# First stage of an eight-core trunk kernel: x tiles without a ring, first weight slot in halves, sum of squares on VectorE, angles in two parts, early table load, own tokens by DMA

## The edit

The raw tiles of x get a home each (in regions that hold the gates and c_nat later) instead of a ring. The first weight slot is loaded, rounded and split in two halves, and the second x tile is handled between them. VectorE adds the squares; GpSimd copies the own tokens of x_hi and x_lo, four tiles at a time; the own tokens of x come by a DMA of a new input before the cq slots. The mask and p are loaded at k = 4 and rounded at k = 12, the angles are computed after k = 9 and k = 11, the sines after k = 14. A small activation stands ahead of the loop on ScalarE, between two of its DMA issues. There are 22 warm-up products in place of 16. The stat products write bank 1 and not bank 0, and the cq products stand ahead of the three waits on c_nat and var_x that they followed.

```diff
--- before.py
+++ after.py
@@ -202,10 +202,14 @@
 U_ROOT = K_ROOT + PAIRS + 1
 
 K_RING = 4
-X_CHUNKS = ((0, 1), (1, 4), (4, 8), (8, 12), (12, KT))
-X_RING = 8
-X_BEFORE_SLOT = {0: (0,), 1: (1,), 2: (2,), 4: (3,), 6: (4,)}
-WARM_PRODUCTS = 16
+X_CHUNKS = ((0, 1), (1, 2), (2, 4), (4, 8), (8, 12), (12, KT))
+X_HOMES = (8, 12)
+X_BEFORE_SLOT = {1: (2,), 2: (3,), 3: (4,), 4: (5,)}
+X_OWN_BEFORE = FIRST["cq"]
+OWN_COPIES = 4
+SIDE_LOADS, SIDE_ROUNDED, SINES_AT = 4, 12, 14
+ANGLES_AT = {9: 0, 11: 1}
+WARM_PRODUCTS = 22
 
 
 def build(nc, A, out):
@@ -241,7 +245,7 @@
 
         B = overlay(
             "stage_region",
-            [("x_hi", [P, KT, T], F32R), ("x_lo", [P, KT, T], F32R), ("x_raw", [P, X_RING, T], F32),
+            [("x_hi", [P, KT, T], F32R), ("x_lo", [P, KT, T], F32R), ("x_front", [P, X_HOMES[0], T], F32),
              ("angle", [P, 4, TT * HALF], F32), ("total", [P, T], F32), ("p_raw", [P, 2, PLE_KT, TOK], F32),
              ("mask", [P, T], F32)],
             [("c_hi", [P, TT, LORA], F32R), ("c_lo", [P, TT, LORA], F32R), ("cT_hi", [P, LT, T], F32R),
@@ -265,12 +269,12 @@
              ("t_nat", [P, CHUNK], F32), ("out_sb", [P, 2, PER, OWN], F32), ("h2_sq", [P, KT, TOK], F32)],
 
             [("gap", 4 * 2 * TT * LORA), ("early_a", [P, 2, SLOT], F32), ("gap", EARLY_GAP), ("early_b", [P, 2, SLOT], F32)])
-        N = overlay("c_region", [("c_nat", [P, TT, CKV], F32)],
+        N = overlay("c_region", [("c_nat", [P, TT, CKV], F32)], [("x_back", [P, KT - X_HOMES[1], T], F32)],
                     [("oc_hi", [P, LT, GROUP * TOK], F32R), ("oc_lo", [P, LT, GROUP * TOK], F32R)])
         O = overlay("own_region", [("xo_hi", [P, KT, TOK], F32R), ("xo_lo", [P, KT, TOK], F32R)],
                     [("yT_hi", [P, KT, TOK], F32R), ("yT_lo", [P, KT, TOK], F32R)])
         x_own = sb("x_own", [P, KT, TOK])
-        gates = sb("gates", [P, D])
+        G = overlay("gates_region", [("gates", [P, D], F32)], [("x_middle", [P, X_HOMES[1] - X_HOMES[0], T], F32)])
         squares = sb("squares", [P, 2, T])
         cols = sb("cols", [P, NCOLS])
         p_hi, p_lo = sb("p_hi", [P, 2, PLE_KT, TOK], F32R), sb("p_lo", [P, 2, PLE_KT, TOK], F32R)
@@ -324,8 +328,10 @@
 
         raw_loaded = [sem(f"raw_loaded{i}") for i in range(RAW + len(EARLY))]
         last_loaded = [sem(f"last_loaded{i}") for i in range(KPS)]
+        first_loaded, first_hi, first_split = sems("first_loaded", "first_hi", "first_split")
         weights_hi, weights_split, weights_used = sems("weights_hi", "weights_split", "weights_used")
         cols_loaded, pos_loaded, mask_loaded, p_loaded = sems("cols_loaded", "pos_loaded", "mask_loaded", "p_loaded")
+        x_own_loaded = sem("x_own_loaded")
         x_loaded = [sem(f"x_loaded{i}") for i in range(len(X_CHUNKS))]
         consts_ready, consts_r = sems("consts_ready", "consts_rounded")
 
@@ -373,6 +379,12 @@
         def slot_of(stage, chunk, q):
             return SLOT_AT[(stage, chunk), q]
 
+        def x_raw(a, b):
+
+            home = sum(a >= h for h in X_HOMES)
+            first = (0,) + X_HOMES
+            return (B["x_front"], G["x_middle"], N["x_back"])[home][:, a - first[home]:b - first[home], :]
+
         def raw_slot(s):
             b, w = RAW_BUFFER[s], WIDTH[s]
             if b < RAW:
@@ -415,16 +427,19 @@
 
         @block.sync
         def _(sp):
-            for s in range(SLOTS):
+            def load_x(c):
+                a, b = X_CHUNKS[c]
+                sp.dma_start(x_raw(a, b), A["x"][a:b].rearrange("k p n -> p k n")).then_inc(x_loaded[c], 16)
+
+            load_x(0)
+            sp.dma_start(raw_slot(0)[:, 0:CKV], A["w_ckv"][0][:, 0:CKV]).then_inc(first_loaded, 16)
+            load_x(1)
+            sp.dma_start(raw_slot(0)[:, CKV:], A["w_ckv"][0][:, CKV:]).then_inc(raw_loaded[0], 16)
+            for s in range(1, SLOTS):
                 for c in X_BEFORE_SLOT.get(s, ()):
-                    a, b = X_CHUNKS[c]
-                    if b > X_RING:
-                        sp.wait_ge(x_split, b - X_RING)
-                        sp.wait_ge(x_squared, b - X_RING)
-                        sp.wait_ge(own_copied, b - X_RING)
-                    r = a % X_RING
-                    sp.dma_start(x_raw[:, r:r + b - a, :], A["x"][a:b].rearrange("k p n -> p k n")).then_inc(
-                        x_loaded[c], 16)
+                    load_x(c)
+                if s == X_OWN_BEFORE:
+                    sp.dma_start(x_own[:], A["x_own"]).then_inc(x_own_loaded, 16)
                 if RAW_BEFORE[s] is not None:
                     sp.wait_ge(weights_split, RAW_BEFORE[s] + 1)
                 if RAW_BUFFER[s] in (RAW, RAW + 1):
@@ -459,17 +474,11 @@
             pool.wait_ge(consts_ready, 4)
             pool.tensor_tensor(fold[:], ident[:, 0:OWN], ident[:, OWN:], ALU.add).then_inc(consts_ready, 1)
 
-            for k in range(KT):
-                pool.wait_ge(x_split, k + 1)
-                pool.tensor_copy(xo_hi[:, k, :], f32(x_hi[:, k, 0:TOK]))
-                pool.tensor_copy(xo_lo[:, k, :], f32(x_lo[:, k, 0:TOK]))
-                pool.tensor_copy(x_own[:, k, :], x_raw[:, k % X_RING, 0:TOK]).then_inc(own_copied, 1)
-                pool.wait_ge(x_squared, k + 1)
-                if k == 0:
-                    pool.tensor_copy(total[:], squares[:, 0, :]).then_inc(x_summed, 1)
-                else:
-                    pool.wait_ge(x_summed, k)
-                    pool.tensor_tensor(total[:], total[:], squares[:, k % 2, :], ALU.add).then_inc(x_summed, 1)
+            for k in range(0, KT, OWN_COPIES):
+                some = slice(k, k + OWN_COPIES)
+                pool.wait_ge(x_split, k + OWN_COPIES)
+                pool.tensor_copy(xo_hi[:, some, :], f32(x_hi[:, some, 0:TOK]))
+                pool.tensor_copy(xo_lo[:, some, :], f32(x_lo[:, some, 0:TOK])).then_inc(own_copied, 1)
 
             def root(n, dst, src, rows=P):
 
@@ -520,7 +529,9 @@
             for k in range(KT):
                 s = FIRST["ckv"] + k // 2
                 pe.wait_ge(x_split, k + 1)
-                if k % 2 == 0:
+                if k == 0:
+                    pe.wait_ge(first_split, 1)
+                elif k == 1 or k % 2 == 0:
                     pe.wait_ge(weights_split, s + 1)
                 for t in range(TT):
                     tok = slice(t * P, (t + 1) * P)
@@ -533,11 +544,11 @@
                 if k % 2:
                     mm.then_inc(weights_used, 1)
 
-            pe.wait_ge(x_summed, KT)
+            pe.wait_ge(x_summed, KT - 1)
 
             pe.wait_ge(c_taken_a, 1)
             for t in range(TT):
-                mm = pe.matmul(banks[:, 0, STAT_COL + t:STAT_COL + t + 1], total[:, t * P:(t + 1) * P], ones[:, 0:1],
+                mm = pe.matmul(banks[:, STAT_BANK, STAT_COL + t:STAT_COL + t + 1], total[:, t * P:(t + 1) * P], ones[:, 0:1],
                                start=True, stop=True)
             mm.then_inc(stat_done, 1)
 
@@ -560,12 +571,12 @@
                 mm.then_inc(weights_used, 1)
 
 
-            pe.wait_ge(own_copied, KT)
+            pe.wait_ge(own_copied, KT // OWN_COPIES)
+            for q in range(SPC):
+                dense_slot("cq", 0, q, DENSE["cq"], (xo_hi, xo_lo), TOK)
             pe.wait_ge(c_taken_a, 2)
             pe.wait_ge(c_taken_v, 2)
             pe.wait_ge(var_ready, 1)
-            for q in range(SPC):
-                dense_slot("cq", 0, q, DENSE["cq"], (xo_hi, xo_lo), TOK)
 
             def turn_latents(n):
 
@@ -878,40 +889,58 @@
                             act.wait_ge(last_loaded[b], 16)
                             act.activation(w_hi[:, s % RING, w], raw_slot(s)[:, w], ACT.Copy).then_inc(weights_hi, 1)
                         continue
+                    if s == 0:
+                        act.wait_ge(first_loaded, 16)
+                        act.activation(w_hi[:, 0, 0:CKV], raw_slot(0)[:, 0:CKV], ACT.Copy).then_inc(first_hi, 1)
+                        act.wait_ge(x_loaded[1], 16)
+                        round_x(1)
+                        act.wait_ge(raw_loaded[0], 16)
+                        act.activation(w_hi[:, 0, CKV:2 * CKV], raw_slot(0)[:, CKV:], ACT.Copy).then_inc(weights_hi, 1)
+                        continue
                     act.wait_ge(raw_loaded[RAW_BUFFER[s]], 16 * RAW_LOADS[s])
                     act.activation(w_hi[:, s % RING, 0:WIDTH[s]], raw_slot(s), ACT.Copy).then_inc(
                         weights_hi, 1)
                 hi_next[0] = max(hi_next[0], min(upto + 1, SLOTS))
 
+            def round_x(k):
+                act.activation(x_hi[:, k, :], x_raw(k, k + 1)[:, 0, :], ACT.Copy, scale=col("norm0", k)).then_inc(xh_done, 1)
+
             act.dma_start(cols[:], A["cols"]).then_inc(cols_loaded, 16)
+            act.wait_ge(consts_ready, 3)
+            act.activation(shift[:, 0:1], ones[:, 0:1], ACT.Copy)
             act.dma_start(pos_i[:], A["pos"]).then_inc(pos_loaded, 16)
-            act.dma_start(mask[0:TOK], A["mask"]).then_inc(mask_loaded, 16)
```

(108 more changed lines are left out.)

## What the kernel has to compute

```python
def rmsnorm(x, g):
    x32 = x.astype(jnp.float32)
    y = x32 * lax.rsqrt(jnp.mean(x32 * x32, axis=-1, keepdims=True) + EPS)
    return (y * g.astype(jnp.float32)).astype(x.dtype)

def mla_mixer(u, w_in, q_norm_g, kv_norm_g, w_q_up, w_kv_up, qn_g, kn_g, w_out, cos, sin):
    z = u @ w_in
    c_q, c_kv, k_rope, gate = jnp.split(
        z, [Q_LORA, Q_LORA + KV_LORA, Q_LORA + KV_LORA + QK_ROPE], axis=-1)
    q = (rmsnorm(c_q, q_norm_g) @ w_q_up).reshape(bsz, s_len, N_HEADS, QK_HEAD)
    kv = (rmsnorm(c_kv, kv_norm_g) @ w_kv_up).reshape(bsz, s_len, N_HEADS, QK_NOPE + V_HEAD)
    ...
    return (jax.nn.silu(gate) * o) @ w_out

def reference(x, ...):
    cos, sin = rope_tables(positions)
    h = x
    for i in range(DEPTH):
        u = rmsnorm(h, norm_g[i])
        ...   # even layer: mla_mixer, odd layer: shortconv_mixer
        h = h + y
        e = rmsnorm(p[i] @ ple_w_proj[i], ple_norm_g[i])
        h = h + jax.nn.sigmoid(h @ ple_w_gate[i] + ple_b_gate[i]) * e
    return h
```

## The kernel as it stood

| | us |
|---|---|
| time, median of 3 runs | 704.28 |
| span of the profiled execution, slowest core | 703.5 |
| other cores of the same execution | 694.6 to 702.7 |
| PE busy | 622.5 (88%) |
| DVE busy | 528.1 (75%) |
| ACT busy | 474.8 (67%) |
| POOL busy | 89.9 (13%) |

### Profiler output for the unedited kernel

The page is one execution under the profiler, slowest core; times in us unless marked ns, Lnnn a source line. Parts: engine busy times, 40 slices in busy tenths (PEclk is TensorE's granted clock), DMA queues, the critical chain, the costliest instruction groups (busy, mean ns, idle before and its releaser), DMA issues.

```text
span 703.5 us, 8614 instructions; the slowest of 8 cores (694.6 to 703.5 us)
## 1 busy us (share of the span) xinstructions
PE 622.5 (88%) x3364; PEld 454.9 (65%) x3364; DVE 528.1 (75%) x544; ACT 474.8 (67%) x523; POOL 89.9 (13%) x96
## 2 busy tenths in 40 slices
PE   6969999989999999999998987987977977777686
PEld 6969656667888888856654546655555545555464
DVE  2576889786555555699989989878778777879776
ACT  4546778784666555877677757767656677866674
POOL 2868110002010000010004410000000000100000
PEclk9989999997999999999999999999999999999998
DMA  8586599995011124649999999999999999999992
GB/s 243 164 247 240 208 284 337 334 313 185 14 61 61 61 82 171 247 159 291 322 349 340 337 322 325 345 337 345 332 323 337 347 339 340 327 332 338 342 337 74
DMA packets 29029, 184.50 MB, mean 262 GB/s; under 512 B 3195, under 2 KB 3963, under 8 KB 8637
## 3 DMA queue, kind: packets, MB, share of 16 engines
q1 hardware_dynamic: 28480, 183.51, 78.2%
q10 hardware_dynamic: 509, 0.43, 0.2%
HBM read 183.41 MB, written 0.52 MB: 261 GB/s over the span
## 4 chain that ended last, share of the span: by engine, by line
PE 36%; issue 29%; DMA 14%; DVE 13%; ACT 7%; POOL 1%; POOLq 0%; SPq 0%; ACTq 0%; DVEq 0%
PE banks L500 9%; PE banks L502 9%; PE banks L501 9%; DVE w_lo L1170 9%; DMA w_raw<-in_w_ple 8%; ACT w_hi L882 5%; PE banks L678 3%; DMA w_raw<-in_w_ckv 3%; DMA w_raw<-in_w_bout 2%; PE banks L649 2%; DMA w_raw<-in_w_conv 1%; PE banks L558 1%; PE banks L559 1%; PE banks L666 1%; PE banks L667 1%
## 5 line engine op out<-in xcount | busy, mean ns | idle before, releaser
L1170 DVE TENSOR_TENSOR w_lo<-w_raw,w_hi 128x2048 fp32r<-128x2048 f32 (+2 forms) x171 | 379.7, 2231 | 89.5 <-ACT w_hi L882 88.9
L882 ACT ACTIVATE w_hi<-w_raw 128x2048 fp32r<-128x2048 f32 (+2 forms) x171 | 317.6, 1860 | 121.1 <-DMA w_raw<-in_w_conv 53.2
L558 PE MATMUL banks<-w_hi,u_both 128*128 128x512 f32 x192 | 82.0, 427 | 37.0 <-DVE w_lo L1170 36.4
L559 PE MATMUL banks<-w_lo,u_both 128*128 128x512 f32 x192 | 78.1, 407 | 0.0
L558 PEld LDWEIGHTS banks<-w_hi,u_both 128*128 128x128 f32 x192 | 37.4, 195 | 57.4 <-DVE w_lo L1170 26.7
L500 PE MATMUL banks<-w_hi,u_hi 128*66 128x512 f32 x128 | 51.1, 399 | 3.4 <-DVE w_lo L1170 3.3
L502 PE MATMUL banks<-w_hi,u_lo 128*66 128x512 f32 x128 | 50.4, 393 | 0.0
L501 PE MATMUL banks<-w_lo,u_hi 128*66 128x512 f32 x128 | 50.3, 393 | 0.0
L500 PE MATMUL banks<-w_hi,x_hi 128*128 128x288 f32 x128 | 40.2, 314 | 8.6 <-DVE x_lo L1229 5.4
L559 PEld LDWEIGHTS banks<-w_lo,u_both 128*128 128x128 f32 x192 | 37.7, 196 | 6.8
L501 PE MATMUL banks<-w_lo,x_hi 128*128 128x288 f32 x128 | 39.6, 309 | 0.0
(11 more groups left out here) (267 smaller groups left out, 1300.9 us busy)
## 6 DMA issues: line engine op xcount, KB each, us to landing
w_raw<-in_w_conv SPq DMA_DIRECT2D x64, 1024.0 KB, 10.9
w_raw<-in_w_ple SPq DMA_DIRECT2D x31, 1024.0 KB, 10.8
w_raw<-in_w_gate SPq DMA_DIRECT2D x16, 1024.0 KB, 7.8
w_raw<-in_w_bout SPq DMA_DIRECT2D x16, 1024.0 KB, 10.9
w_raw<-in_w_aout SPq DMA_DIRECT2D x12, 1024.0 KB, 6.3
w_raw<-in_w_kv SPq DMA_DIRECT2D x7, 1024.0 KB, 9.3
w_raw<-in_w_q SPq DMA_DIRECT2D x8, 768.0 KB, 6.9
w_raw<-in_w_ckv SPq DMA_DIRECT2D x8, 576.0 KB, 10.7
```

What stands on the lines that cost most here:

```text
L558: pe.matmul(dst, still[0][:, k, :], mh, start=k == 0, stop=False)
L559: mm = pe.matmul(dst, still[0][:, k, :], ml, start=False, stop=k == KT - 1)
L882: act.activation(w_hi[:, s % RING, 0:WIDTH[s]], raw_slot(s), ACT.Copy).then_inc(weights_hi, 1)
L1170: dve.tensor_tensor(w_lo[:, s % RING, 0:WIDTH[s]], raw_slot(s), f32(w_hi[:, s % RING, 0:WIDTH[s]]), ALU.subtract).then_inc(weights_split, 1)
```

## A guess before measuring

TensorE, broken by late operands, was taken to bound the ckv stage; ending it 11 us earlier, plus perhaps 0.5 us from the cq products, was to reach the end whole: 692.5 us forecast, range 688 to 698.

## Timing with the edit

Change in run time: -0.93%.

The changed kernel took 696.42 us (median of 5 executions, 695.23 to 696.63), the kernel before 701.39 us in the executions that it is compared with (median of 5, 700.66 to 704.79). The ratio is 0.9907, with a 95% interval of 0.9879 to 0.9934: about 6.5 us faster (the two medians lie 5.0 us apart), where 11.8 us were forecast from 704.28 us. Every ratio here is formed without the executions in which the cores of a die ran visibly longer at a lower clock, so it can differ from the quotient of the two medians beside it.

A forecast was written before the change was run, and what follows sets the result against it.

The forecast's parts named there:

- That TensorE bounds the stage and is broken by late operands: Ckv stage: 384 matmuls make 51 us when fed but took 61 us; with the change the stage ends near 62 us.
- 10 us too many: Ckv stage before: 5.4 us idle for x_lo, 3.2 us for the first w_lo, nearly 3 us of half clock.
- Where the stops came from: Larger gap in ckv: second DMA wave held back by the ring, and angles keeping VectorE from 36.03 to 43.03 us.
- The sums on VectorE as a mere cost of 0.64 us a tile: Sums of squares bring VectorE to 2.0 us a tile, 32 us plus 7.5 us, under the 51 us of TensorE.
- The first product 2.5 us earlier, worth as much at the end: Start of ckv: first matmul moves from 12 to about 9.5 us, by the halves and the early table.
- The size of the shift, 11 us: End of the ckv stage moves from near 73 us to near 62 us.
- The shift should reach the end whole: Behind ckv: TensorE is full up to 140 us and DMA idles in the attention, so the 11 us stay whole.
- The cq products without their waits, 0.5 us: Cq products: issued without their waits, they give perhaps 0.5 us.
- The way to the other side: VectorE falls behind after each part of the angles, cq and gate weights come late; ends at 705 us; slower 0.03.

## Afterwards

### Why the prediction was right in direction and too large by 5 us

The main cause of the 6.5 us (ratio 0.9907) is two parts of the change together: VectorE instead of GpSimd adds the squares, and the angles are computed in two parts with tiles between them. The kernel before with these two alone came to 0.9906. With either put back in the changed kernel the ratio rose, to 0.9963 for the sums and 0.9957 for the angles, and the ckv stage ended 4.5 to 4.8 us later on the mean of the cores. Keeping the ring of eight places for the raw tiles, or loading the first weight slot whole, cost nothing (0.9903 and 0.9894). What both parts do is to let x_lo come in time: before, TensorE stood still for 3.3 to 5.7 us near 44 us, waiting for x_lo; in the changed kernel no wait for x_lo in the stage is longer than 0.9 us.

Point by point:

- **That TensorE bounds the stage and is broken by late operands: right.** The forecast was an end of the ckv stage near 62 us; it is 62.3 us, as a mean of the cores.
- **What the stage lost before: one term misread.** Of the 10 us too many, 3.2 us were put down to the first w_lo. That wait ended at 10.76 us, ahead of the stage's first product, and so was no part of the stage; the first product was at 10.8 us on that core and not near 12. Within the stage the 5.4 us for x_lo and the lower clock behind them are shown.
- **Where the stops came from: the angles are shown, the ring only as a link.** The prediction named both. Put back in one piece, the angles stop TensorE for 3.41 us and leave it at a granted clock of 0.50 behind. With the ring kept the stage ended at 61.5 us and the time did not change, and the kernel before with the sums and the angles changed alone had the ring with all its waits, too, and ended the stage at 62.5 us. In the kernel before the change, the ring held back a load of x until 23.67 us because GpSimd, busy with sums, copied own tokens late; with the sums on VectorE the same load went out at 21.39 us. A kernel with the ring alone taken away was not run.
- **The sums on VectorE as a mere cost of 0.64 us a tile: wrong in sign.** They take 685 ns each, near the forecast, but GpSimd's additions cost VectorE more than time on another engine: with them on GpSimd, x_lo of the first tiles took 1411 ns instead of 750 and a small step of the angles 1216 instead of 273. The Trainium skill, page "SBUF — State Buffer", section "Who interferes with whom", says that a VectorE instruction with two inputs in SBUF contends with a GpSimd instruction that reads SBUF; the durations of x_lo, which reads x and x_hi, agree. The small step reads one input and was longer all the same. The kernel before had the sign in its own trace: x_lo took 929 ns in the mean there, where the prediction took 0.67 us from a row of the chain. It did see GpSimd next to VectorE, but only as a danger that the change would bring, and not as a load that it takes away. How the price in the kernel before divides between longer VectorE instructions, the load of x that GpSimd delayed and ScalarE's 15.8 us of waiting for GpSimd's sums, no run separates.
- **The first product 2.5 us earlier, worth as much at the end: the start moved, the end did not.** It came 1.9 us earlier (9.0 against 10.9 us). Giving up the halves gave 1.6 us of it back, and the gate stage still ended at 125.0 us.
- **The size of the shift, 11 us: mis-sized at 8.5.** It was taken from windows of the profile's slowest core up to 73 us. The last ckv product starts at 71.9 us on that core, between 68.5 and 73.3 us on the eight, 70.8 in the mean. That profile was also of the slowest execution, 704.79 us, where the median is 701.39. At most 1.6 us more is the clock of the changed kernel's profile: its cores 0 and 1, the only ones at 1.00 through the whole stage, end it at 60.7 us.
- **"The shift should reach the end whole": the step that failed.** Of 8.5 us at the end of the stage, 6.6 were left when VectorE copied c_nat and 5.9 when the gate stage ended; in the changed kernel with the ring kept it was 7.2 of 9.3 us, and with the first slot loaded whole 7.3 of 9.0 us, and no core of these two profiles was granted the 0.81 of the changed kernel's (last section). The prediction compared VectorE's work (39.5 us) with TensorE's 51 us as sums over the stage. But until about 30 us VectorE can't work ahead: ScalarE waits in four stops, 7.3 us, for weights on their way, and VectorE behind it. From 36 us on it is busy but for two stops of 1.87 and 1.05 us (the first while ScalarE loads the sine table and makes the sines): sums, angles, x_lo, w_lo, the rotary tables and the weights of two cq slots come one behind the other, and the copies of c_nat stand last in that queue, at 64.2 us, when TensorE's last product of the stage had started at 62.3 and, on cores 0 and 1, at 60.7. With 16 of VectorE's small steps for the angles left out (about 5 us of work, since the nine steps of the second part ran from 44.24 to 46.99 us and eight of nine fell away in each part), c_nat was copied at 60.4 us, the gate stage ended at 122.0 us, and the ratio fell to 0.9851. The time from the end of ckv to the end of the gate stage was 61.2 us in that kernel, as before the change (61.5), and 64.1 us in the changed one. So at the end of the stage VectorE, and no longer TensorE, sets the pace, at a price of 1.7 to 2.6 us.
- **The cq products without their waits, 0.5 us: not measurable.** The kernel with the sums and the angles changed alone kept these waits (TensorE stood 0.5 to 2.5 us for var_x) and came to the same ratio.
- **The way to the other side** was VectorE falling behind after the angles. It happened, at a price of 2 to 3 us and not of the whole gain.

That the changed kernel's 696.42 us fall into the forecast range of 688 to 698 us owes something to luck: the forecast started from 704.28 us, and the ratio 0.9907 makes 697.7 us of that, close to the range's end. The kernel before took 701.39 us in the executions of the comparison.

The lower granted clock of six cores in the changed kernel's profile costs some of what is missing at the gate stage's end: cores 0 and 1 end it at 124.8 us in the mean, cores 2 and 3 at 126.1, cores 4 to 7 at 127.3, all eight at 126.3. In the time it can be no more than a small part, since the changed kernels with the ring kept and with the first slot whole, whose profiles show all cores at 0.974 to 0.988, came to 0.9903 and 0.9894, hardly a microsecond from 0.9907.

What stays open: the gain at the end of the gate stage (5.9 us in the mean) and that of the time (6.5 us) agree, but in the profiled executions the last output is made 9.6 us earlier. These two executions were the slowest of the kernel before and the fastest of the changed one, 704.79 and 695.23 us; where the 3.7 us behind the gate stage come from was not traced. The early table load, own tokens by DMA and the sines within the loop were not tried one by one; together with ring, halves and the cq order they are worth nothing that can be measured, by the run of the two parts alone.

### What to carry to other kernels

When two engines feed a third, compare their work not as sums over the stage but from the moment at which their inputs have landed to the moment at which the next stage needs them; what queues last on the feeder bounds the next stage. Cut long serial work on a feeder into pieces shorter than its lead over the engine that it feeds. Idle time listed before an engine's first product is not idle time of the stage. And before work is moved off GpSimd or onto it, look at how long VectorE's instructions are beside it, not only at GpSimd's own share. Size a shift from all cores of a median execution, not from the slowest core's page.

### What the runs showed of the hardware

An addition of 128x512 float32 took 685 ns on VectorE and 1376 ns on GpSimd before, twice as much; with the sums put back on GpSimd beside the busier VectorE of the changed kernel, single ones took up to 4060 ns. The Trainium skill, page "GPSIMD Engine Reference", section "3.1 Elementwise — side-by-side cycle accounting", gives a ratio of 1.96 for this operation at four times the size, which agrees with the 685 and 1376 ns.

In the changed kernel's profile six cores were granted neither of TensorE's two levels (1.2 and 2.4 GHz) for a part of the ckv stage, but 0.81 of the full clock, without any idle time of TensorE before: cores 4 and 5 from about 17 to 47 us, cores 6 and 7 from 22 to 45, cores 2 and 3 from 20 to 36. Cores 0 and 1 stayed at 1.00. Cores 4, 2 and 0 in the same stretch:

```profile
28.00:32.00 4.00, 4.00 (x29) 4.00 (x29) 1.61 (x2) 2.30 (x3) 0.77 (x2) 0.81 1.00 319
```

```profile
28.00:32.00 4.00, 4.00 (x29) 4.00 (x28) 1.91 (x3) 2.30 (x3) 0.76 (x2) 0.81 0.99 311
```

```profile
28.00:32.00 4.00, 4.00 (x33) 4.00 (x32) 1.83 (x3) 2.30 (x4) 0.76 (x2) 1.00 1.02 312
```

At 0.81, 29 products start in the time of 33. The Trainium skill, page "TensorE: Matmul & The Clock Gate", section "Seeing it yourself", describes a current limit that takes a whole die to 13/16 of the clock. The level agrees with 0.81, the extent does not: here the clock fell in pairs of cores, at different times, and cores 0 and 1 kept 1.00 while cores 2 and 3 of the same die had 0.81. In all five executions of the changed kernel cores 4 to 7 had a mean granted clock of 0.940 to 0.959. No other profile here shows 0.81, though all eight cores were as busy there; why is open.
